# Attention two heads at a time: column halves alternate in the value matmuls, row halves in the A and C scores

**Trace summary.** One profiled execution on the slowest core, in us unless ns is written; L12 is line 12 of the kernel. 1 busy time (PEld: TensorE's weight loads), 2 busy tenths in 40 slices (PEclk: granted clock), 3 DMA queues, 4 the chain that ended last, 5 costly groups with the idle time before them and its releaser, 6 DMA issues.

```text
span 2271.0 us, 42347 instructions
## 1 busy us (share of the span) xinstructions
PE 2230.9 (98%) x16810; PEld 2106.6 (93%) x16810; DVE 1057.1 (47%) x1519; ACT 658.0 (29%) x997; POOL 292.4 (13%) x281
## 2 busy tenths in 40 slices
PE   7999999999999999999999999999999999999996
PEld 7999999996678999999999999999866799999996
DVE  7444433344555544443344444333455465444334
ACT  4222222224443322222232231222344433222222
POOL 2000011203334000001100000112032330000012
PEclk9999999999999999999999999999999999999998
DMA  4222223430001222222222222225300013222232
GB/s 155 84 89 86 84 93 102 174 113 34 10 20 47 93 83 91 85 92 94 93 85 83 87 88 93 92 94 186 106 10 1 29 47 109 86 83 92 87 99 86
DMA packets 54663, 191.05 MB, mean 84 GB/s; under 512 B 6360, under 2 KB 8280, under 8 KB 54040
## 3 DMA queue, kind: packets, MB, share of 16 engines
q1 hardware_dynamic: 47664, 171.59, 23.0%
q10 hardware_dynamic: 6900, 18.10, 2.1%
HBM read 182.85 MB, written 7.41 MB: 84 GB/s over the span
## 4 chain that ended last, share of the span: by engine, by line
PE 97%; DVE 2%; issue 0%; ACT 0%; ACTq 0%; POOL 0%; DVEq 0%; POOLq 0%
PE banks L902 80%; PE banks L1131 4%; PE banks L1099 2%; PE banks L1031 2%; PE banks L1007 2%; PE banks L1067 2%; DVE xg_lo L684 1%; PE banks L1018 1%; PE banks L1065 1%; PE banks L1071 1%; PE banks L1014 1%; PE banks L921 0%; PE banks L1136 0%; PE banks L1137 0%; DVE x L888 0%
## 5 line engine op out<-in xcount | busy, mean ns | idle before, releaser
L902 PE MATMUL banks<-xg_hi,w_hi 128*128 128x272 f32 x3456 | 726.9, 292 | 18.9 <-DVE xg_lo L684 18.6
L902 PE MATMUL banks<-xg_lo,w_hi 128*128 128x272 f32 x3456 | 717.4, 288 | 0.0
L902 PE MATMUL banks<-xg_hi,w_lo 128*128 128x272 f32 x3456 | 717.0, 288 | 0.0
L902 PEld LDWEIGHTS banks<-xg_hi,w_hi 128*128 128x128 f32 x3456 | 544.1, 189 | 23.2 <-DVE xg_lo L684 21.5
L680 DVE SCALAR_TENSOR_TENSOR w_lo<-raw,w_hi 128x1024 fp32r<-128x1024 f32 (+1 forms) x323 | 423.8, 1312 | 296.1 <-ACT w_hi L419 295.4
L902 PEld LDWEIGHTS banks<-xg_lo,w_hi 128*128 128x128 f32 x3456 | 549.0, 189 | 0.0
L902 PEld LDWEIGHTS banks<-xg_hi,w_lo 128*128 128x128 f32 x3456 | 543.3, 189 | 0.0
L419 ACT ACTIVATE w_hi<-raw 128x1024 fp32r<-128x1024 f32 (+1 forms) x323 | 333.0, 1033 | 617.5 <-PE banks L902 578.5
L902 PE MATMUL banks<-h_hi,w_hi 128*128 128x272 f32 x1408 | 292.2, 289 | 0.0
L902 PE MATMUL banks<-h_lo,w_hi 128*128 128x272 f32 x1408 | 290.3, 287 | 0.0
L902 PE MATMUL banks<-h_hi,w_lo 128*128 128x272 f32 x1408 | 290.0, 287 | 0.0
(11 more groups left out here) (130 smaller groups left out, 1705.7 us busy)
## 6 DMA issues: line engine op xcount, KB each, us to landing
raw<-w_stream SPq DMA_DIRECT2D x323, 512.0 KB, 3.4
mla_quv<-w_mla ACTq DMA_DIRECT2D x2, 2048.0 KB, 10.0
bias<-bias_in ACTq DMA_DIRECT2D x2, 1698.5 KB, 6.7
x<-x_in SPq DMA_DIRECT2D x4, 272.0 KB, 6.0
x<-x_in ACTq DMA_DIRECT2D x4, 272.0 KB, 6.1
av_out<-vt ACTq DMA_DIRECT2D x2, 544.0 KB, 2.8
ak_out<-ak ACTq DMA_DIRECT2D x2, 544.0 KB, 4.0
ckv_out<-ckv ACTq DMA_DIRECT2D x2, 544.0 KB, 3.2
```

Source lines behind the costliest of these rows:

```text
L902: done = mm(banks[:, 2 * (job % PAIRS) + half, 0:HALF], w[slot][:, wk], v[:, half * HALF:(half + 1) * HALF], start=first and n == 0, stop= ...
```

**Timings so far.**

| what | us |
|---|---|
| time, median of 3 runs | 2272.9 (2269.87 to 2275.08) |
| span of the profiled execution | 2271.0 |
| TensorE busy in it | 2230.9 |
| VectorE / ScalarE / GpSimd busy in it | 1057.1 / 658.0 / 292.4 |
| of the stretch 580 to 600: TensorE / VectorE / ScalarE / GpSimd | 20.00 / 10.40 / 9.77 / 6.23 |
| of the stretch 600 to 620 | 20.00 / 11.80 / 11.45 / 6.87 |
| of the stretch 660 to 680 | 20.00 / 8.83 / 8.51 / 7.58 |
| granted clock of TensorE, 620 to 640 and 700 to 720 | 0.91 |
| granted clock of the other stretches of 20 us from 540 to 760 | 1.00 |

**Computes.**

```python
# A: 4 heads, own chunk of 64 and 8 before it;  C: 4 heads on 2 key heads, own chunk and 2 before it, with a sink column
s = einsum('bnqhd,bnkhd->bnhqk', q, k) * d ** -0.5 + bias
p = softmax(where(valid, s, NEG))
o = einsum('bnhqk,bnkhd->bnqhd', p, v)
# B: 8 heads, latent attention, chunk-causal over all rows
s = (einsum('bqhc,bkc->bhqk', q_lat, ckv) + einsum('bqhr,bkr->bhqk', q_rope, kr)) * MLA_SCALE
o = einsum('bhqk,bkc->bqhc', softmax(where(visible, s, NEG)), ckv)   # then times w_uv
x = x + concatenate([o_a, o_b, o_c]) @ w_out
```

**Modification.** TensorE takes two items in each step. It makes the four or so transposes of both, the scores of both, the first extra product, then the value matmuls of both items in turn (tile k of the one, tile k of the other), which go to the two halves of the PSUM partitions, and then the second extra product. Heads of C are taken in the order 0, 2, 1, 3, so that neighbours use different row halves of the array; bias rows and output weights are permuted on the host to match. The sampled items order their value matmuls so that two neighbours go to different halves. VectorE and ScalarE also take two items at a time, and the reciprocals come first on VectorE. The choice of a bank for an extra product changes at the start of a group.

```diff
+C_ORDER = (0, 2, 1, 3)
-    if e % 2 == 0 or (m >= 0 and (place_in_group(m) == 0 or group_end(m) is not None)):
+    if e % 2 == 0 or (m >= 0 and (place_in_group(m) <= 1 or group_end(m) is not None)):
         return X_BANK
...
 # ScalarE
             def items(l):
                 for n in range(NI + LAGS):
+                    if n % 2 == 0:
+                        copy_transposed(l, n - TR_LAG)
+                        copy_transposed(l, n + 1 - TR_LAG)
+                        exponential(l, n)
+                        exponential(l, n + 1)
...
 # VectorE
             def items(l):
                 for n in range(NI + LAGS):
+                    if n % 2 == 0:
+                        inverse_sum(l, n - 2)
+                        inverse_sum(l, n - 1)
+                        copy_transposed(l, n - TR_LAG)
+                        copy_transposed(l, n + 1 - TR_LAG)
+                        biased_max(l, n)
+                        biased_max(l, n + 1)
...
 # TensorE
+            def pair_times_values(l, n):
+                t, kind, h = ITEMS[n]
+                free_place(l, n)
                 if t < QT:
+                    free_place(l, n + 1)
                     tiles = key_tiles(n)
                     for k in range(tiles):
+                        for m in (n, n + 1):
+                            row = key_range(m)[0] // P + k
+                            done = mm(place(m, place_in_group(m), P), value_tile(kind, ITEMS[m][2], row, P), pts[m % P_RING][:, k, :],
+                                      start=k == 0, stop=k == tiles - 1)
+                            if k == tiles - 1:
+                                done.then_inc(head_done, 1)
+                    return
+                for m in (n, n + 1):
+                    if m != n:
+                        free_place(l, m)
+                    kind, h = ITEMS[m][1:]
+                    for i0 in (0, 2):
+                        for new, rows in ((0, P), (1, SAMPLE)):
+                            for i in (i0, i0 + 1):
+                                q = slice(SAMPLE * i, SAMPLE * (i + 1))
+                                head = C_ORDER[i] if kind == "C" else h + i
+                                done = mm(place(m, 4 * place_in_group(m) + i, SAMPLE), value_tile(kind, head, QT + 1 - new, rows),
+                                          pts[m % P_RING][0:rows, 1 - new, q], start=new == 0, stop=new == 1)
+                    done.then_inc(head_done, 1)
             def items(l):
-                for n in range(NI + LAGS):
+                for n in range(0, NI + LAGS, 2):
...
-                    if S_RING <= n < NI:
-                        pe.wait_ge(probs_set, nth(probs_set, l, n - S_RING + 1))
-                    if 0 <= n - TR_LAG < NI:
-                        transpose_probs(l, n - TR_LAG)
-                    if n < NI:
-                        scores(l, n)
+                    if S_RING <= n + 1 < NI:
+                        pe.wait_ge(probs_set, nth(probs_set, l, n + 1 - S_RING + 1))
+                    for m in (n - TR_LAG, n + 1 - TR_LAG):
+                        if 0 <= m < NI:
+                            transpose_probs(l, m)
+                    for m in (n, n + 1):
+                        if m < NI:
+                            scores(l, m)
                     if n in EXTRA_OF:
                         extra_product(l, EXTRA_OF[n])
                     if 0 <= n - PV_LAG < NI:
-                        times_values(l, n - PV_LAG)
+                        pair_times_values(l, n - PV_LAG)
+                    if n + 1 in EXTRA_OF:
+                        extra_product(l, EXTRA_OF[n + 1])
```

More of the change, by code:

```diff
@@ L86 @@
 QT = SEQ // P
-ITEMS_AC = [(t, g, h) for t in range(QT) for g in "AC" for h in range(4)] + [(QT, g, 0) for g in "AC"]
+C_ORDER = (0, 2, 1, 3)
+ITEMS_AC = [(t, g, h) for t in range(QT) for g in "AC" for h in (range(AH) if g == "A" else C_ORDER)] + [(QT, g, 0) for g in "AC"]
 ITEMS_B = [(t, "B", h) for t in range(QT) for h in range(BH)] + [(QT, "B", h) for h in (0, 4)]
@@ L92 @@
 GROUPS = 2 * (QT + 1)
+assert NI % 2 == 0 and FIRST_B % 2 == 0
 S_RING, T_RING, P_RING = 3, 2, 4
@@ L491, in extra_result, with copy_transposed @@
                     done.then_inc(extra_act, 1)
+            def copy_transposed(l, m):
+                if not 0 <= m < NI or by_vector(m):
+                    return
+                act.wait_ge(transposed, nth(transposed, l, m + 1))
+                if m >= P_RING:
+                    act.wait_ge(head_done, nth(head_done, l, m - P_RING + 1))
+                k = key_tiles(m)
+                nc.scalar.activation(pts[m % P_RING][:, 0:k, :],
+                                     banks[:, T_BANKS[m % T_RING], 0:k * P].rearrange("p (a b) -> p a b", b=P),
+                                     ACT.Copy).then_inc(copied_act, 1)
@@ new lines, in exponential @@
+            def exponential(l, n):
+                if n >= NI:
+                    return
+                w = score_width(n)
+                act.wait_ge(max_set, nth(max_set, l, n + 1))
+                if n >= P_RING:
+                    act.wait_ge(transposed, nth(transposed, l, n - P_RING + 1))
+                nc.scalar.activation(probs[n % P_RING][:, 0:w], banks[:, S_BANKS[n % S_RING], 0:w], ACT.Exp,
+                                     bias=nmx[:, n:n + 1], accum_out=rs[:, n:n + 1]).then_inc(probs_set, 1)
@@ L493, in items @@
             def items(l):
                 for n in range(NI + LAGS):
[L495 to L503, removed]
@@ L755, in extra_result, with biased_max @@
                                                    ALU.mult, ALU.add).then_inc(extra_dve, 1)
+            def biased_max(l, n):
+                if n >= NI:
+                    return
+                t, g, h = ITEMS[n]
+                w = score_width(n)
+                scores = banks[:, S_BANKS[n % S_RING], 0:w]
+                dve.wait_ge(scored, nth(scored, l, n + 1))
+                if g == "A":
+                    b = BIAS_SA if t == QT else BIAS_A + h * A_W + A_W - w
+                    nc.vector.tensor_tensor(scores, scores, bias[:, b:b + w], ALU.add).then_inc(biased, 1)
+                elif g == "C":
+                    b = BIAS_SC if t == QT else BIAS_C + h * C_W + C_W - w
+                    nc.vector.tensor_tensor(scores[:, 0:w - 1], scores[:, 0:w - 1], bias[:, b:b + w - 1], ALU.add).then_inc(biased, 1)
+                    nc.vector.tensor_copy(scores[:, w - 1:w], bias[:, b + w - 1:b + w]).then_inc(biased, 1)
+                elif t < QT:
+                    nc.vector.memset(scores[0:CHUNK, w - CHUNK:w], NEG).then_inc(biased, 1)
+                if g != "B" or t < QT:
+                    dve.wait_ge(biased, nth(biased, l, bias_steps(n + 1)))
+                nc.vector.tensor_reduce(nmx[:, n:n + 1], scores, AX, ALU.max, negate=True).then_inc(max_set, 1)
@@ new lines, in copy_transposed @@
+            def copy_transposed(l, m):
+                if not 0 <= m < NI or not by_vector(m):
+                    return
+                dve.wait_ge(transposed, nth(transposed, l, m + 1))
+                if m >= P_RING:
+                    dve.wait_ge(head_done, nth(head_done, l, m - P_RING + 1))
+                bank = banks[:, T_BANKS[m % T_RING], :]
+                if ITEMS[m][0] == QT:
+                    nc.vector.tensor_copy(pts[m % P_RING][0:SAMPLE, 0, :], bank[0:SAMPLE, 0:P])
+                    nc.vector.tensor_copy(pts[m % P_RING][:, 1, :], bank[:, P:2 * P]).then_inc(copied_dve, 1)
+                else:
+                    k = key_tiles(m)
+                    nc.vector.tensor_copy(pts[m % P_RING][:, 0:k, :], bank[:, 0:k * P].rearrange("p (a b) -> p a b", b=P)).then_inc(copied_dve, 1)
@@ L757, in items, with inverse_sum @@
+            def inverse_sum(l, m):
+                if not 0 <= m < NI:
+                    return
+                dve.wait_ge(probs_set, nth(probs_set, l, m + 1))
+                nc.vector.reciprocal(rinv[:, m:m + 1], rs[:, m:m + 1]).then_inc(sum_inv, 1)
             def items(l):
                 for n in range(NI + LAGS):
[L759 to L791, removed]
+                    if n % 2 == 0:
[5 more added lines that the diff above has]
+                        biased_max(l, n + 1)
@@ L1081, in scores @@
                         else:
-                            j, k = divmod(i, CH // CKV)
+                            j, k = divmod(C_ORDER[i], CH // CKV)
                             r = slice(HD * j, HD * j + HD)
@@ L1106, in value_tile, with free_place @@
                 return vac[0:rows, row, at:at + HD]
-            def times_values(l, n):
-                t, kind, h = ITEMS[n]
+            def free_place(l, n):
                 g = item_group(n)
@@ L1112, in times_values @@
                 pe.wait_ge(copied, nth(copied, l, copies(n, by_vector(n))))
-                bank = O_BANKS[g % 2]
                 if place_in_group(n) == 0:
@@ L1116, in times_values @@
```

(21 more changed lines are left out.)

**Forecast.** TensorE was taken to set the time between 540 and 705 us. Savings of 15, 8, 3 and 2 us, less 9 taken back, gave net 19 us a layer, 38 in two: 2235 us, range 2212 to 2258.

**After the run.** The kernel now needs 2.7% less time.

The changed kernel takes 2212.3 us (median of 4 runs, 2207.5 to 2216.5) where the kernel before takes 2272.9 us. The ratio is 0.9731, with a 95% interval of 0.9714 to 0.9749: 61 us less. A fourth execution of the kernel before took 11537 us and is left out. The profiled execution after is the longest of its four (2216.5 us), so the two profiled spans, 2271.0 and 2214.4 us, are only 56.6 us apart.

What follows compares the result with a forecast made beforehand.

Steps and rivals of the forecast that it cites:

- Value matmuls, forecast 15 us a layer from overlap: On TensorE, alternating column halves run together: 292 matmuls a layer at about 0.065 instead of 0.12 us, minus 15 us.
- The argument from the sampled A scores: Eight score matmuls to four column groups take 0.41 us, not over 1.1 us, so alternating column halves should overlap too.
- Changes of form, forecast 8 us a layer: On TensorE, steps between transposes, scores and values cost 0.1 us or more each; pairs halve their number: minus 8 us.
- A and C scores, forecast 3 us a layer from overlap at the seam only: On TensorE, scores of two heads overlap only where one's second pass meets the other's first pass: minus 3 us.
- Sampled value matmuls, forecast 2 us a layer: On TensorE, the value matmuls of the sampled rows mix forms half as often: minus 2 us a layer.
- Taken back, forecast 9 us a layer: Scores wait for a nearer exponential, second extra products sharing a bank wait for a reader, VectorE's idle shrinks: 9 us back.
- the shorter distance in the ring: Scores on TensorE wait for an exponential only one pair back; counted within the 9 us taken back.
- The other side of the forecast: TensorE waits about 2 us in most of 37 pair steps, clock drops: 2290 us likely, 2330 worst; slower 0.11.

**Why the prediction came out right in direction and too small in size.**

The forecast was 2235 us (2212 to 2258), 38 us faster; the kernel takes 2212.3 us, 61 us faster, at the very edge of the range: it lies inside by 0.3 us, and that is luck, since two terms of the sum were sized too small.

The main cause of the outcome is that value matmuls whose results go to different halves of the PSUM partitions run at the same time, two heads in the time of one, and that they come in pairs. In one layer they cost 41.9 us before and 22.1 us after: 15.2 us of that is the overlap (with both heads of a pair forced into one column half they cost 37.3 us, and the kernel 2232.3 instead of 2212.3 us), 4.6 us the halved number of changes of form, that is of the part of the array that a matmul fills. The kernel before with this part alone, the new order of the sampled value matmuls with it, takes 2212.8 us. The pairing of everything else, the alternating row halves among it, adds nothing measurable to that: what it saves goes into waits and into time at half clock. Taken apart from the other end, two-item steps with no prompt heads overlapping bring 28.7 us, the row halves on top of them 11.4 us and the column halves on top of both 20.0 us, each less the new waits that it brings.

**Value matmuls, forecast 15 us a layer from overlap.** Right: 15.2 us. The argument from the sampled A scores, eight matmuls in 0.41 us where one after another would take over 1.1 us, carried over from four column groups to two halves. By itself it was weaker than it looked: those scores use different row halves too, so they could not tell which of the two made the overlap. The sampled B scores of the same trace, which fill all 128 rows, could have told; eight of them also take 0.41 us:

```profile
684.24 0.48 PE L1080 MATMUL banks<-kb,q_place 128*32 128x160 f32 x8
684.65 1.09 PE L1131 MATMUL banks<-pts,vb 128*64 128x128 f32 x8
```

**Changes of form, forecast 8 us a layer.** Too small. The prediction took "0.1 us or more" for each at its lower bound; 8 us are 80 of them at that price. Single starts give the rest: the last matmul of one form runs 109 ns and then 93 ns pass before the first of the next form, while a group of the same form follows at 109 or 110 ns as if it were the same group (transposes before B scores); and behind the first one the spacing is 153 to 160 ns instead of 109 for value matmuls, and 107 ns too long for scores. That is 0.14 to 0.2 us for one change. Outside the sampled value matmuls TensorE changed form 203 times in a layer and now does 110 times: 93 fewer are 13 to 19 us. With two-item steps and no overlap in the pairs of prompt heads the first layer's attention took 170.4 instead of 185.0 us, that is 14.6 us less, in which 3.5 us of the sampled value matmuls are and against which stand 3.6 us of new waits. Some 1.5 us of it are clock and not form, since that layer of the kernel before ran 3.4 us at half clock and the other none (an estimate by the price of half clock found in the last section, 4.5 us for 10.2 us). The Trainium skill, TensorEngine Tiling (Array Packing), section Key Properties, says that changing the tiling mode drains TensorE; the trace agrees and gives the 93 ns.

**A and C scores, forecast 3 us a layer from overlap at the seam only.** This step failed. It let the second head's first instruction run only beside the first head's second, as if TensorE started matmuls strictly in turn. The trace shows four C scores of two heads in 0.63 us, the time of two before: a complete overlap. The trace of the kernel before had the sign already: of the eight sampled score instructions (four heads, two instructions each, written head by head) four start 6 to 7 ns apart and the other four 140 ns later, so no head's second instruction comes before the last head's first. Ordering the heads so that both of a pair sit in one row half puts the first layer's A and C scores from 10.9 to 17.8 us, 6.9 us, and the kernel from 2232.3 to 2243.6 us.

**Sampled value matmuls, forecast 2 us a layer.** 7.3 us became 4.2 us.

**Taken back, forecast 9 us a layer.** Right in size: named waits (idle times of TensorE over 0.15 us) went from 0.8 to 9.6 us in the first layer, most of them for the exponential, as the shorter distance in the ring had suggested. Two parts of it were not foreseen: 2.7 us once a layer behind a table load on ScalarE, and more half clock (10.2 us instead of 3.4 us in the first layer), which costs some 3 us (an estimate by the same price). The other side of the forecast, waits of about 2 us in most steps, did not come: the longest wait but that one is 1.2 us.

The sum: the forecast saved 28 us a layer and took back 9; the trace of the first layer shows 36 us saved (27.3 us net and 8.8 us more of named waits). Of the 8 us of difference 4 us are the scores and 1 us the sampled rows. The rest is what the changes of form gave beyond the forecast, less what the half clock took.

That the full change and its value part alone end at the same time shows what the waits and the clock are worth. By the first layer's groups of TensorE, pairing the scores as well saves 12.7 us in A and C scores and transposes, and costs 8.4 us more in waits and 3.3 us more in B scores and extra products. The latter is mostly half clock: in layers without any, that sum is 87.8 us with single scores and 88.3 us with pairs.

**What to carry to other kernels.**

Where a float32 matmul fills half of the array, put neighbours into different halves, and look at the time from the start of a group to the start of the next one, not at the mean duration, which stayed at 284 to 286 ns. Count the changes of form on TensorE: at 0.14 to 0.2 us each, grouping like work paid 28.7 us here with no overlap but that of the sampled heads, whose value matmuls gave some 7 us of it. Group only what needs no result soon: value matmuls in pairs brought hardly a wait (1.3 us a layer instead of 0.8 us), scores in pairs shortened the distance to the exponential, and the waits and the lower clock ate what the pairs saved.

**What was not expected of the hardware.**

TensorE's matmuls of different halves do not start in the order of the program. With four matmuls (instructions) of one head written before four of another, the second head's first started 14 ns after the first head's first, and the pairs went on at about 109 ns. That it is the second head's is inferred: in one half no two start less than 109 ns apart. With eight and eight the group took 1.51 us, between 1.02 us (alternating) and 1.90 us (one half). The Trainium skill, TensorE: Matmul & The Clock Gate, section Part 3: Packing small matmuls, has matmuls start and end strictly in order of the program; these runs do not agree, and they decide.

The granted clock fell to 1.2 GHz in two stretches of each layer's attention in the changed kernel. The two stretches of its first layer in which it did, from the busy time by stretch (the stretch and its length, then busy time of TensorE, weight loads, VectorE, ScalarE and GpSimd, then the clock as a share of 2.4 GHz, the DMA share and GB/s):

```profile
520.00:540.00 20.00, 17.08 (x61) 7.46 (x59) 6.52 (x28) 11.16 (x30) 7.11 (x10) 0.91 0.14 55
...
600.00:620.00 20.00, 18.72 (x141) 15.33 (x139) 10.50 (x50) 8.62 (x34) 5.22 (x13) 0.83 0.00 1
```

The first follows the wait of 2.74 us, the second steps with waits of 0.44 and 0.84 us and the sampled value matmuls. Together they are 10.2 us at half clock in each layer. The run with the alternation undone shows what that costs: its first layer has none and took 155.7 us, its second has the same 10.2 us and took 160.2 us, 4.5 us for the same instructions. The waits alone do not decide it. The first layer of that run has the same wait of 2.74 us and keeps the full clock, and the kernel before falls to half clock at 623 us with no named wait, right after 4 us of small value matmuls of the sampled rows. What does decide it was not settled.
